# Activation tables of ScalarE loaded by hand, with one table for Ln and Exp

### Which function is being tuned?

```python
n1 = rmsnorm(x, norm1_w)
dn_qkv, dn_a, dn_b, dn_gate, sb_qkv, gate_logits = jnp.split(n1 @ w_in, SPLIT_IDX, axis=-1)
dq, dk, dv = jnp.split(jax.nn.silu(causal_dwconv(dn_qkv, dn_conv_w)), 3, axis=-1)
beta = jax.nn.sigmoid(dn_b)
g = -jnp.exp(dn_A_log) * jax.nn.softplus(dn_a + dn_dt_bias)
o_dn = rmsnorm(gated_delta_rule(l2norm(dq), l2norm(dk), dv, g, beta), dn_norm_w) * jax.nn.silu(dn_gate)
o_sb = stick_breaking_attention(sq, sk, sv)          # sigmoid(z), sigmoid(-z), running products
gate_dn, gate_sb = jnp.split(jax.nn.sigmoid(gate_logits), 2, axis=-1)
x = x + (gate_dn * (o_dn @ w_proj_dn) + gate_sb * (o_sb @ w_proj_sb)) @ w_out
gate, up = jnp.split(causal_dwconv(rmsnorm(x, norm2_w) @ ffn_w_up, ffn_conv_w), 2, axis=-1)
x = x + (jax.nn.silu(gate) * up) @ ffn_w_down
return rmsnorm(x, norm_f_w)
```

### What does the change do?

In the head's slots 0, 1, 5, 6 and the last two, the call stands ahead of the waits; in slot 9 the sigmoid table is loaded; the square root of the MLP's norm has its load ahead of the loop of squares, and Silu's load stands ahead of the MLP's loop. At other places the call stands behind the wait and directly ahead of the function. The small dummy Sqrt ahead of the final norm becomes a load.

```diff
 EPS = 1e-6
 BIG = 1e30
+SIGMOID_TABLE, SQRT_TABLE, LOG_EXP_TABLE, SILU_TABLE = 2, 3, 6, 18
 HEADS = 8
...
         attn_vec, attn_pool = sem("attn_vec"), sem("attn_pool")
         gates_done, x_rstd = sem("gates_done"), sem("x_rstd")
+
+        tables = [None]
+
+        def use_table(act, table):
+
+            if tables[0] != table:
+                tables[0] = table
+                act.add_instruction(mybir.InstLoadActFuncSet(name=nc.get_next_instruction_name(), act_func_set_id=table,
+                                                             ins=[], outs=[]))
 
...
                     if h or u == DN_K or half:
                         act.wait_ge(silus, silus_before(h, name, half))
+                    use_table(act, SIGMOID_TABLE)
                     act.activation(sig[:, halves(half)], y[:, halves(half)], ACT.Sigmoid).then_inc(sigmoids, 1)
...
                     if h:
                         act.wait_ge(silus, step(h - 1, SILUS, "g"))
+                    use_table(act, SIGMOID_TABLE)
                     act.activation(sig_o[:, :], nq[:, O0:2 * P], ACT.Sigmoid).then_inc(sigmoids, 1)
...
                     act.wait_ge(own_read, O + 1)
                     act.wait_ge(silus, step(h, SILUS, "q"))
+                    use_table(act, SIGMOID_TABLE)
                     act.activation(sig_o[:, :], ng[h % 2][:, :], ACT.Sigmoid).then_inc(sigmoids, 1)
...
 
             if t == 0:
+                use_table(act, LOG_EXP_TABLE)
                 act.wait_ge(delta_products, step(h, D_PE, "k1"))
...
                 out(logs[:, 1, :], sums[:, 1, :], ACT.Ln, bias=eps[:, :]).then_inc(delta_act, 1)
             if t == 1:
+                use_table(act, LOG_EXP_TABLE)
                 act.wait_ge(delta_products, step(h, D_PE, "q"))
...
                     last.then_inc(delta_act, 1)
             if t == 5:
+                use_table(act, LOG_EXP_TABLE)
                 act.wait_ge(delta_products, step(h, D_PE, "gq"))
...
                 out(dec, dec, ACT.Exp, scale=-1.0).then_inc(delta_act, 1)
             if t == 6:
+                use_table(act, LOG_EXP_TABLE)
                 act.wait_ge(delta_vec, step(h, D_DVE, "T"))
...
                         last = out(vb[:, chunk(n)], side_bank[i][:, chunk(q)], scale=col(BETA, n))
                     last.then_inc(delta_act, 1)
+            if t == 9:
+                use_table(act, SIGMOID_TABLE)
             level, part = level_at(t)
...
                 out(vnew[:, :], dbank[1][:, chunk(1)]).then_inc(delta_act, 1)
             if t == NORM_SLOT:
+                use_table(act, LOG_EXP_TABLE)
                 act.wait_ge(delta_products, step(h, D_PE, f"ds{TB - 1}"))
                 out(osq[:, :], dbank[0][:, O0:2 * P], ACT.Square).then_inc(delta_act, 1)
             if t == NORM_SLOT + 1:
+                use_table(act, LOG_EXP_TABLE)
                 act.wait_ge(delta_products, step(h, D_PE, "ss"))
...
                 if t == Z_SLOT + 1 - i:
                     act.wait_ge(attn_products, step(h, A_PE, "z"))
+                    use_table(act, SIGMOID_TABLE)
                     act.activation(keep[:, halves(i)], z_pair[i], ACT.Sigmoid, scale=-SCALE).then_inc(attn_act, 1)
                 if t == Z_SLOT + 3 - i:
+                    use_table(act, SIGMOID_TABLE)
                     act.activation(beta[:, halves(i)], z_pair[i], ACT.Sigmoid, scale=SCALE).then_inc(attn_act, 1)
             if t == HALO_SLOT:
                 act.wait_ge(attn_products, step(h, A_PE, "hz"))
+                use_table(act, SIGMOID_TABLE)
                 act.activation(hkeep, z_bank[0:HALO, 0:HKEYS], ACT.Sigmoid, scale=-SCALE).then_inc(attn_act, 1)
             if t == HALO_SLOT + 1:
+                use_table(act, SIGMOID_TABLE)
                 act.activation(hbeta, z_bank[0:HALO, 0:HKEYS], ACT.Sigmoid, scale=SCALE).then_inc(attn_act, 1)
...
 
 
+                    use_table(act, SQRT_TABLE)
                     act.activation(inv[:, 0:1], eps[:, :], ACT.Copy)
...
                     def softplus():
                         act.wait_ge(tab_dve, TAB_DVE["negabs"])
+                        use_table(act, LOG_EXP_TABLE)
                         act.activation(t2, t1, ACT.Exp).then_inc(tab_act, 1)
...
                     def decays():
                         act.wait_ge(tab_dve, TAB_DVE["left"])
+                        use_table(act, LOG_EXP_TABLE)
                         act.activation(t2, tab[:, :, G, :], ACT.Exp).then_inc(tab_act, 1)
...
                                        sum_bank[:, 64:128].rearrange("p (h n) -> p h n", h=HEADS),
                                        ACT.Exp).then_inc(tab_act, 1)
+                        use_table(act, SIGMOID_TABLE)
                         act.activation(tab[:, :, BETA, :], ab[:, HEADS:, :], ACT.Sigmoid).then_inc(tab_act, 1)
...
                         for g in gates_read(t):
                             act.wait_ge(own_read, FIRST_GATE + g + 1)
+                            use_table(act, SIGMOID_TABLE)
                             act.activation(gates[:, g, :], gates[:, g, :], ACT.Sigmoid).then_inc(gates_done, 1)
+                    use_table(act, SQRT_TABLE)
                     for m in range(KB):
...
                     act.wait_ge(sq_summed, KB)
                     act.activation(rstd2, psum[:, 2, 0:OWN], ACT.Sqrt, bias=eps[:, :], scale=1.0 / D).then_inc(f_std, 1)
+                    use_table(act, SILU_TABLE)
                     for f in range(FB):
...
                         act.activation(a_hi[f % DOWN_RING][:, :], a_ffn[f % DOWN_RING], ACT.Copy).then_inc(a_high, 1)
 
-                    act.activation(rstdf, eps[:, :], ACT.Sqrt)
+                    use_table(act, SQRT_TABLE)
                     act.wait_ge(down_done, FB)
```

### What did one profiled run look like?

How to read it: one execution, slowest core, us unless ns; L and a number is a source line. 1 busy time by engine, 2 the same in 40 slices (tenths; PEclk the granted TensorE clock), 3 DMA queues, 4 the chain that set the end, 5 groups by cost and what they waited for, 6 DMA issues and landing times. The chain is left out here.

```text
span 965.9 us, 15613 instructions; the slowest of 8 cores (943.6 to 965.9 us)
## 1 busy us (share of the span) xinstructions
PE 920.1 (95%) x6176; PEld 777.2 (80%) x6176; DVE 561.8 (58%) x1071; ACT 400.4 (41%) x927; POOL 329.6 (34%) x249
## 2 busy tenths in 40 slices
PE   5999998998999899989989998999889999999997
PEld 4778877886887788778868877887779899999996
DVE  7673583468258635844682576358433423688886
ACT  7237432743545174417434542744155320322222
POOL 4742441434144214414341433045111100254443
PEclk9799998999999899989999999999989999988888
DMA  8330012103000200121120003000116838787782
GB/s 255 99 105 28 23 46 64 44 23 87 23 22 23 88 23 23 31 79 30 38 88 14 32 22 88 22 23 20 47 20 193 253 111 282 254 287 265 264 279 87
DMA packets 21848, 91.91 MB, mean 95 GB/s; under 512 B 3088, under 2 KB 4368, under 8 KB 16016
## 3 DMA queue, kind: packets, MB, share of 16 engines
q1 hardware_dynamic: 21776, 90.92, 29.4%
HBM read 90.38 MB, written 0.52 MB: 94 GB/s over the span
## 5 line engine op out<-in xcount | busy, mean ns | idle before, releaser
L300 PE MATMUL psum<-n_hi,w_hi 128*128 128x512 f32 x512 | 233.0, 455 | 11.6 <-DVE n_lo L1124 11.6
L300 PE MATMUL psum<-n_hi,w_lo 128*128 128x512 f32 x512 | 207.1, 405 | 0.0
L300 PE MATMUL psum<-n_lo,w_hi 128*128 128x512 f32 x512 | 207.1, 404 | 0.0
L300 PEld LDWEIGHTS psum<-n_hi,w_hi 128*128 128x128 f32 x512 | 100.1, 195 | 25.0 <-issue 9.6
L300 PEld LDWEIGHTS psum<-n_hi,w_lo 128*128 128x128 f32 x512 | 99.4, 194 | 23.9
L247 POOL TENSOR_TENSOR w_lo<-w_raw,w_hi 128x1024 fp32r<-128x1024 f32 x31 | 77.8, 2510 | 108.7 <-ACT w_hi L241 108.7
L300 PEld LDWEIGHTS psum<-n_lo,w_hi 128*128 128x128 f32 x512 | 100.4, 196 | 9.7
L1341 PEld LDWEIGHTS psum<-scratch,ring 128*128 128x128 f32 x704 | 95.2, 217 | 2.1 <-issue 0.5
L1341 PE MATMUL psum<-scratch,ring 128*128 128x130 f32 x704 | 95.5, 302 | 0.4 <-DVE scratch L1485 0.4
L549 ACT ACTIVATE R<-psum 64x256 f32<-64x256 f32 x96 | 36.3, 378 | 134.0 <-PE psum L510 133.4
L267 PE MATMUL psum<-n_own,wo 128*128 128x130 f32 (+1 forms) x640 | 82.9, 279 | 2.2 <-DVE pre_q L339 1.2
(11 more groups left out here) (236 smaller groups left out, 1658.1 us busy)
## 6 DMA issues: line engine op xcount, KB each, us to landing
ring<-w_tail SPq DMA_DIRECT2D x45, 1024.0 KB, 6.6
wo<-w_own SPq DMA_DIRECT2D x40, 512.0 KB, 6.9
w_raw<-w_frame SPq DMA_DIRECT2D x32, 512.0 KB, 3.7
scratch<-x_t SPq DMA_DIRECT2D x16, 256.0 KB, 8.4
x_own<-x_t SPq DMA_DIRECT2D x1, 520.0 KB, 13.6
nfw<-norm_f SPq DMA_DIRECT2D x1, 512.0 KB, 4.7
out<-scratch SPq DMA_DIRECT2D x2, 256.0 KB, 2.1
taps<-ffn_conv SPq DMA_DIRECT2D x1, 66.0 KB, 4.8
```

What stands on the lines that cost most here:

```text
L300: mm = pe.matmul(gemm_bank[half], w[U % 2][:, k, :], a[:, k, halves(half)], start=(k == 0 and j == 0), stop=(k == KB - 1 and j == 2))
```

### How long did it take before?

| | |
|---|---|
| median of 3 runs | 968.67 us (966.85 to 969.87) |
| the profiled execution, span of its slowest core | 965.9 us |
| spans of the eight cores in it | 943.6 to 965.9 us |
| PE busy | 920.1 us (95%) |
| ACT busy | 400.4 us (41%), 927 instructions |
| DVE, POOL busy | 561.8 us (58%), 329.6 us (34%) |

### Did it help?

The kernel needs nearly the same time, 0.34% more.

The kernel became slower: 972.78 us in the median of 17 runs, beside 969.01 us in 17 runs of the kernel before. The ratio is 1.0034 with a 95% interval of 1.0022 to 1.0045, so the change costs about 3.3 us (2.1 to 4.4). Some runs of every kernel are some per cent slower, with a lower clock on one die, and the ratios and the medians of the experiments leave these out.

The account below looks back on a forecast made before the run. The prediction took TensorE to bound the kernel where the change acts; terms of 0.4 + 0.5 us, about 1 us of gain, gave a forecast of 967.7 us, no change by the bound, with a range of 963.5 to 970.5 us.

Parts of the forecast that it names:

- TensorE bounds the heads: Through the heads TensorE's queue of projection matmuls runs on while other engines work; TensorE is busy 920.1 of 965.9 us.
- waits of 17.5 us in all for the state: TensorE's largest wait, 2.5 us in each of seven heads, on VectorE's state update; no table load before it, so no gain.
- 3.7 us at the change of blocks: TensorE's wait following a chain over VectorE and GpSimd whose start TensorE's queue sets; 0 to 1 us of it counted.
- about 25 loads go: In the loop over heads, 41 ScalarE table loads at 1.28 us become two a head, saving some 32 us of ScalarE.
- the other removed loads are hidden under matmuls: Removed loads other than the MLP norm's Sqrt load were claimed hidden under matmuls; the whole sum was about 1 us.
- a wait in the MLP's norm: The 1.28 us Sqrt load stood between sums and root; TensorE's 0.4 us wait there was to go.
- most of the loads left over stand in idle time: Of the two table loads left per head, one for Ln and Exp and one for Sigmoid, most stand in ScalarE's idle time.
- the granted clock: Slowest core granted 0.005 less clock would end about 4 us later, at 972.7 us; slower by over 0.3% had chance 0.12.

### Why was the prediction wrong?

The main cause: each head is cut into 50 slots, and the change loads the sigmoid table in slot 9, nine slots early. So the first sigmoid of a head ends about 1.4 us earlier, measured against TensorE's queue, and two GpSimd instructions move up with it: a product with that sigmoid, and the split that computes the low parts of the next head's weights. VectorE's second convolution tap, a multiply-add, now ends behind the split and no longer between the two, and lasts 2.96 us in place of 1.82. VectorE's next instruction, the copy of an intermediate X of the triangular inverse, comes 0.36 us late for the matmul that needs it, that matmul lasts 0.08 us more, and a head grows from 87.0 to 87.4 us. At 0.42 to 0.44 us each, seven heads make 2.9 to 3.1 us, beside the 3.3 us (2.1 to 4.4) measured. Without that one load the kernel took 1.0002 of the time before (0.9986 to 1.0017). With the early load and as many other loads in a head as before it took 1.0047 (1.0033 to 1.0061), where the longer heads explain some 3 us of 4.6 and the rest stays open. With the early load but an eighth of the split it took 0.9987 (0.9973 to 1.0001).

The Trainium skill, "SBUF — State Buffer", section "Who interferes with whom", says that a VectorE instruction with two inputs in SBUF contends with a GpSimd instruction that reads SBUF, and that one with at most one such input does not, outside VectorE's two-port modes. The traces agree: the taps of the stretches shown, which read two tiles in SBUF, took 1.04 to 2.96 us where GpSimd was at work from their start, and 0.75 us clear of it, and the copy of X out of PSUM took 0.69 us in the kernel before while the split of the weights ran beside it.

- That TensorE bounds the heads: right. Its waits of 17.5 us in all for the state and of 3.7 us at the change of blocks are the same before and after. The first was forecast so; of the second, 0 to 1 us was to go, and nothing went.
- That about 25 loads go, some 32 us of ScalarE: right. 51 became 26, and ScalarE's busy time fell from 400.4 to 368.1 us.
- That the other removed loads are hidden under matmuls, and all of them worth about 1 us, 0.4 us of it a wait in the MLP's norm that goes: right in kind. The change without the early load measured 1.0002 (0.9986 to 1.0017), so neither a gain of 1 us nor none can be told from it. The wait in the norm did not go: it is 0.3 us on five of the eight cores of the changed kernel, beside 0.3 to 0.4 on all in the first profile of the kernel before and 0.2 to 0.4 on four in a second profile of it.
- That most of the loads left over stand in idle time, with no term for them in the sum: this is the step that failed. The sum counted the loads that go and gave nothing to the one that moves. That load did move into idle time of ScalarE, but in its old place it had delayed ScalarE's sigmoid by 1.28 us, and with it two GpSimd instructions, so that VectorE's tap could run between them. The move cost 0.42 to 0.44 us in each of seven heads. What a faster ScalarE would set off on the next engines was not followed.
- That the strongest way to a slower kernel is the granted clock, to 972.7 us: the time was close to the 972.78 us measured by luck, and the mechanism was not it. The kernel before, run again, has all its cores at 0.944 to 0.954, the changed one at 0.946 to 0.958, and over 29 runs before and 15 after the mean clock is 0.950 and 0.951. The profile that the prediction rested on, with six cores at 0.97, was not typical.
- That the range of 963.5 to 970.5 us would do: it held no room for a new wait of less than half a microsecond in each head, and seven of them, with the slower matmul behind each, make 2.9 to 3.1 us of the 3.3 lost.

### What carries over to other kernels?

Taking work off an engine with slack moves the start of everything that it releases; follow that to the next two engines before it is called free, above all where VectorE and GpSimd work at the same time. Look for what is repeated in every round: 0.4 us a head outweighed 32 us of ScalarE that nothing waited for. And a difference of granted clocks between two single profiles asks for a second profile of the kernel before, ahead of any explanation.

### What did the runs show of the hardware?

Who gets in first between VectorE and GpSimd turned on small shifts. A tap that started 0.02 us after GpSimd's product ended 0.55 us after the product, ahead of the split; one that started 0.08 us before the product's end, and 0.04 us before the split's recorded start, ended 0.55 us after the split. What stood behind the product in GpSimd's queue made the difference. In the heads of the changed kernel, on all cores, 102 taps started in the last 0.06 us of a GpSimd instruction with no other to follow within 4.7 us, and they took 0.75 us at most; the 48 that started in the last 0.08 us of a product with a split right behind it took 2.93 us or more. Why a split that is ready goes first was not tried.

Reading one tile in SBUF did not keep every instruction of VectorE clear of GpSimd. A product of 128x130 elements with a column of weights (a tensor_scalar) took 0.28 us once with no GpSimd instruction beside it. In each of seven heads of the kernel before it started while one ran and took 3.00 us, until 0.1 us after the end of the next GpSimd instruction. Which mode it ran in, the trace does not say.

A head costs 1.5 or 3 us more where TensorE's clock falls in it. These are two heads that follow each other on core 0 of the kernel before, a stretch inside the second, and one head of the kernel after on its core 7 (stretch and length in us; busy us and instructions of PE, PEld, DVE, ACT, POOL; granted clock; DMA share; GB/s):

```profile
306.60:393.60 87.00, 84.17 (x572) 68.17 (x570) 51.03 (x96) 40.60 (x98) 30.75 (x20) 1.00 0.13 43
393.60:483.70 90.10, 87.14 (x571) 70.71 (x570) 51.09 (x96) 40.58 (x98) 30.74 (x20) 0.96 0.14 42
...
415.00:421.60 6.60, 6.60 (x27) 5.42 (x26) 1.09 (x5) 0.79 (x3) 0.88 (x2) 0.50 0.00 0
```

```profile
123.20:210.60 87.40, 84.34 (x572) 68.03 (x570) 50.74 (x96) 36.65 (x95) 30.48 (x20) 1.00 0.13 43
```

In the second head the clock was granted at 0.50, its 1.2 GHz level, just after TensorE had stood still for 2.48 us for the state of the delta rule (until 414.18 us). The first head has the same wait and no fall. So heads of either kernel are only comparable at the same clock: 87.0 and 87.4 us, both at 1.00.

In the first profile of the kernel before, the clock from 830 us on was 0.83 on core 4 and 0.99 on core 6 of the same die:

```profile
830.00:975.00 145.00, 129.68 (x856) 122.95 (x856) 108.78 (x202) 40.38 (x75) 61.49 (x44) 0.83 0.64 221
```

```profile
830.00:975.00 145.00, 106.32 (x805) 99.83 (x804) 98.56 (x198) 36.51 (x70) 59.23 (x43) 0.99 0.64 213
```

The Trainium skill, "TensorE: Matmul & The Clock Gate", Part 1, says that a peak-current limiter takes a whole die to 13/16 of the clock once three of its cores run dense matmuls. Here the level agrees, 0.81 on cores 4 and 5 from 850 to 920 us, but not the extent: in that profile the other two cores of their die stayed at 1.00, with the same program. The cores fell in pairs: from 830 to 920 us the eight cores of the changed kernel had 0.82, 0.82, 0.83, 0.83, 0.85, 0.85, 0.86 and 0.86.
